# The recurrence's input product and three sums of squares go from VectorE to GpSimd

### What is the reference?

```python
def rms_norm(x, g):
    x32 = x.astype(jnp.float32)
    y = x32 * lax.rsqrt(jnp.mean(x32 * x32, axis=-1, keepdims=True) + EPS)
    return y.astype(x.dtype) * g
...
    a = jnp.exp(log_a)
    b = jnp.sqrt(-jnp.expm1(2.0 * log_a)) * (i * xb.astype(jnp.float32))
    _, hs = lax.associative_scan(_linear_combine, (a, b), axis=1)
    y = hs.astype(x.dtype) * jax.nn.silu(gate)
    return x + y @ w_out
```

### Which lines change?

The sums of squares of the normalisations 2, 3 and 4 go to GpSimd, in four operations of 128x512 (three) and 128x256 (one) in place of VectorE's three; that of normalisation 1 stays. The four products `lru_input` (128x768 each) go to GpSimd behind its squares a * a. VectorE's order in the recurrence is drawn closer together around that, with some low halves ahead of scans and gate products, and ScalarE converts the gated outputs (`y_up`) one half (groups 1 and 3) or two halves (group 2, now after `hi(40)`) later than before.

```diff
-POOL_SUMS = []
-DVE_SUMS = [1, 2, 3, 4]
+POOL_SUMS = [2, 3, 4]
+DVE_SUMS = [1]
...
@@ gpsimd
+            for g in range(LG):
+                pool.wait_ge(lru_s, g + 1)
+                pool.wait_ge(lru_bx, g + 1)
+                i3 = tiles(II + 3 * g, 3)
+                pool.tensor_tensor(i3, i3, tiles(RR + 3 * g, 3), ALU.mult).then_inc(lru_b, 1)
...
+            square_sums(2)
             pool.dma_start(fin_gain[:, :], I["final_norm_2"].rearrange("(o d) -> o d", o=1).to_broadcast([P, D]))\
                 .then_inc(fin_gain_in, 16)
+            square_sums(3)
             for h in range(NH):
                 normalise(NQ + h)
+            square_sums(4)
...
@@ scalar
             hi(35)
+            hi(36)
             y_up(1)
-            for n in range(36, 39):
+            for n in range(37, 41):
                 hi(n)
             y_up(2)
-            for n in range(39, 42):
-                hi(n)
+            hi(41)
+            hi(42)
             y_up(3)
-            hi(42)
             hi(43)
...
@@ vector
-            def lru_input(g):
-
-                dve.wait_ge(lru_s, g + 1)
-                dve.wait_ge(lru_bx, g + 1)
-                i3 = tiles(II + 3 * g, 3)
-                dve.tensor_tensor(i3, i3, tiles(RR + 3 * g, 3), ALU.mult).then_inc(lru_b, 1)
-
...
             lo(28)
-            lru_input(0)
             lru_scan(0)
             lo(29)
             lru_scan(1)
             lru_scan(2)
             lo(30)
-            lru_input(1)
+            lo(31)
             gated_h(0)
-            lo(31)
+            lo(32)
             gated_h_lo(0)
             lru_scan(3)
-            lo(32)
             lru_scan(4)
+            lo(33)
             lru_scan(5)
-            lo(33)
             gated_h(1)
-            lru_input(2)
...
```

More of the change, by code:

```diff
@@ L1771, in _ @@
             lo(30)
-            lru_input(1)
+            lo(31)
             gated_h(0)
-            lo(31)
+            lo(32)
             gated_h_lo(0)
             lru_scan(3)
-            lo(32)
             lru_scan(4)
+            lo(33)
             lru_scan(5)
-            lo(33)
             gated_h(1)
-            lru_input(2)
             lo(34)
             gated_h_lo(1)
+            lo(35)
             lru_scan(6)
-            lo(35)
             lru_scan(7)
+            lo(36)
             lru_scan(8)
-            lo(36)
+            lo(37)
             gated_h(2)
-            lru_input(3)
-            lo(37)
-            lru_scan(9)
             lo(38)
             gated_h_lo(2)
+            lo(39)
+            lru_scan(9)
             lru_scan(10)
-            lo(39)
+            lo(40)
             lru_scan(11)
             gated_h(3)
-            lo(40)
             lo(41)
```

### What does the profiler show before the change?

How to read it: one execution, slowest core, us unless ns; L and a number is a source line. 1 busy time by engine, 2 the same in 40 slices (tenths; PEclk the granted TensorE clock), 3 DMA queues, 4 the chain that set the end, 5 groups by cost and what they waited for, 6 DMA issues and landing times.

```text
span 809.0 us, 15016 instructions
## 1 busy us (share of the span) xinstructions
PE 796.4 (98%) x5557; PEld 728.5 (90%) x5557; DVE 572.6 (71%) x860; ACT 487.2 (60%) x763; POOL 89.4 (11%) x152
## 2 busy tenths in 40 slices
PE   8999999999999999999999999999999999999997
PEld 8999999988898888889998899988999888888885
DVE  5987897976687977786449655556587787877443
ACT  6779956886566655554346456655747565555343
POOL 9405100057400000000000012000000000000000
PEclk9999999999999999999999999999999999999999
DMA  8624565643355766665565545344546576665651
GB/s 266 203 93 127 166 204 183 184 139 97 105 183 156 209 185 204 184 184 196 186 181 174 171 132 163 106 146 155 163 152 181 166 227 186 181 191 181 198 181 53
DMA packets 101045, 136.31 MB, mean 169 GB/s; under 512 B 5064, under 2 KB 86400, under 8 KB 100992
## 3 DMA queue, kind: packets, MB, share of 16 engines
q1 hardware_dynamic: 99232, 133.23, 54.0%
q0 software_dynamic: 1600, 2.28, 1.0%
q10 hardware_dynamic: 160, 0.07, 0.0%
HBM read 134.51 MB, written 1.05 MB: 168 GB/s over the span
## 4 chain that ended last, share of the span: by engine, by line
PE 90%; DVE 5%; ACT 3%; issue 1%; DMA 0%; ACTq 0%; DVEq 0%
PE bank L528 40%; PE bank L597 17%; PE bank L594 10%; PE bank L536 8%; PE bank L641 7%; PE bank L592 2%; DVE w_lo L1535 2%; ACT w_hi L1055 1%; PE bank L825 1%; PE bank L845 1%; ACT arena L1055 1%; PE bank L838 1%; ACT acts L1055 1%; PE bank L1018 1%; DVE arena L1870 1%
## 5 line engine op out<-in xcount | busy, mean ns | idle before, releaser
L1535 DVE TENSOR_TENSOR w_lo<-stage,w_hi 128x1024 fp32r<-128x1024 f32 x249 | 303.2, 1224 | 156.6 <-ACT w_hi L1055 155.9
L528 PE MATMUL bank<-acts,w_hi 128*128 128x256 f32 (+1 forms) x1936 | 353.6, 285 | 2.1 <-DVE arena L1710 0.6
L1055 ACT ACTIVATE w_hi<-stage 128x1024 fp32r<-128x1024 f32 (+1 forms) x251 | 261.5, 1049 | 96.0 <-PE bank L528 48.5
L528 PEld LDWEIGHTS bank<-acts,w_hi 128*128 128x128 f32 x1936 | 301.2, 192 | 7.2 <-issue 4.3
L528 PE MATMUL bank<-acts,w_lo 128*128 128x256 f32 (+1 forms) x968 | 273.7, 283 | 0.0
L597 PE MATMUL bank<-acts,w_hi 128*128 128x512 f32 x616 | 217.6, 396 | 0.0
L594 PE MATMUL bank<-acts,w_lo 128*128 128x256 f32 x704 | 189.7, 280 | 0.0
L528 PEld LDWEIGHTS bank<-acts,w_lo 128*128 128x128 f32 x968 | 185.5, 192 | 0.0
L597 PEld LDWEIGHTS bank<-acts,w_hi 128*128 128x128 f32 x616 | 115.7, 188 | 25.5
L594 PEld LDWEIGHTS bank<-acts,w_lo 128*128 128x128 f32 x704 | 132.7, 188 | 3.6
L1055 ACT ACTIVATE arena<-bank 128x512 f32<-128x512 f32 (+1 forms) x79 | 44.1, 558 | 69.2 <-PE bank L597 46.4
(11 more groups left out here) (188 smaller groups left out, 686.3 us busy)
## 6 DMA issues: line engine op xcount, KB each, us to landing
stage<-ffn_w_gate SPq DMA_DIRECT2D x44, 512.0 KB, 4.4
stage<-ffn_w_up SPq DMA_DIRECT2D x44, 512.0 KB, 4.5
stage<-ffn_w_down SPq DMA_DIRECT2D x44, 512.0 KB, 3.6
stage<-w_in SPq DMA_DIRECT2D x40, 512.0 KB, 3.6
stage<-a_w_in SPq DMA_DIRECT2D x24, 512.0 KB, 4.6
stage<-b_w_in SPq DMA_DIRECT2D x16, 512.0 KB, 3.8
stage<-a_w_out SPq DMA_DIRECT2D x12, 512.0 KB, 3.6
stage<-b_w_out SPq DMA_DIRECT2D x8, 512.0 KB, 3.5
```

Of the source, the lines that this page charges most:

```text
L528: mm = pe.matmul(dst, w[:, slot, c:c + P], a[:, k, :] if isinstance(k, int) else a[:, bass.ds(k, 1), :], start=start and n == 0, stop=stop ...
L1055: return nc.scalar.activation(out_, in_, func, **kw)
L1535: dve.tensor_tensor(w_lo[:, n % RING, 0:w], src, w_hi[:, n % RING, 0:w].bitcast(F32), ALU.subtract)\
```

### How long did it take before?

| | |
|---|---|
| profiled execution, time | 810.75 us |
| its span | 809.0 us |
| TensorE busy | 796.4 us (98%) |
| VectorE busy | 572.6 us (71%) |
| ScalarE busy | 487.2 us (60%) |
| GpSimd busy | 89.4 us (11%) |
| share of TensorE in the chain that ended last | 90% |

### Faster or slower?

The kernel now needs 0.69% more time.

The kernel after takes 816.24 us (median, 816.18 to 816.63) against 810.66 us before: ratio 1.0069, 95% interval 1.0056 to 1.0083, slower by 5.6 us. The profiled execution took 816.22 us, its span is 814.4 us.

A forecast was written before the change was run, and what follows sets the result against it. The prediction took TensorE to bound the kernel where the change acts, and summed 810.7 + 3.3 (turns) + 0.6 (third normalisation's sum) + 0.1 (later conversion) - 0.5 (VectorE's relief) = 814.2 us, range 811.6 to 816.2.

The forecast's parts named there:

- VectorE's relief: Recurrence: four products of 0.95 us and three sums of about 2.3 us leave VectorE; at most a few tenths come back.
- The engines take turns: Recurrence, low halves 28 to 30: GpSimd products of 1.47 us alternate with VectorE's operations; TensorE waits 3.3 us.
- The sum of the third normalisation: Third normalisation: GpSimd's sum ends near 439.5 us, TensorE wants it at 438.88 us; costs 0.6 us.
- The later conversion of the gated outputs: At one product half: converting the gated outputs later costs 0.1 to 0.2 us.
- The strongest case for the other side: Recurrence: GpSimd's four products land in VectorE's pauses, not before low halves; TensorE never waits, time 810.5 us.

### Why the direction was right and the size was not

The change made the kernel slower because GpSimd's four 128x768 products, moved into the recurrence, and VectorE's operations on two tensors stop each other. TensorE works through the weights in halves of 128x1024 and waits, for each, until VectorE has subtracted its low part (a low half). Low halves that took 1.2 us took 2.5 to 2.8 us beside the products, scans between them were stretched in the same way (0.69 to 2.34 us), TensorE waited three times, and that cost 4.2 us of 5.6. With the four products alone put back on VectorE the kernel took 812.27 us against 816.24 us. With the kernel before left as it was and four sums of the same size added on GpSimd, for which nothing waits, it took 817.88 us against 810.60 us; with fills of about the same length, which read nothing, 810.54 us.

The Trainium skill states this in "SBUF — State Buffer", section "SBUF: two separate sides": VectorE and GpSimd share a pair of ports, held for a whole instruction, "the other fully blocks", for a VectorE operation with two inputs in SBUF only against a GpSimd operation that reads. The runs agree: 1.23 us became 2.46 us beside products, and stayed 1.23 us beside fills.

The forecast was 814.2 us (811.6 to 816.2), 3.5 us of loss; 816.24 us lies just outside the range. Point by point:

- *VectorE's relief, 0.5 us taken off the sum for work that leaves VectorE.* This step failed. The forecast said itself that TensorE waited for none of this work and that at most a few tenths come back; no run shows the 0.5 us. TensorE's old waits are the same after the change, within 0.1 us, and nothing came back.
- *The engines take turns, and TensorE is 3.3 us late after three low halves.* Right in mechanism, mis-sized: 4.2 us, the largest error of the sum. The order of turns was as forecast, but each turn took 0.1 to 0.2 us longer than the bare durations added up: the low halves ended at 92.4, 97.4 and 101.3 us, not 92.2, 96.9 and 100.75, which is 0.6 us at the third. TensorE also wanted the third half at 97.31 us, not at the 97.45 us worked out from the chain. The rest is TensorE's restarts: it began up to 0.15 us after a low half had ended, and its first two products behind a stop took 0.47 to 0.50 us in place of 0.40.
- *The sum of the third normalisation is 0.6 us late on GpSimd, the other two have room.* Right in place, mis-sized: with the sums alone moved the kernel took 811.68 us, 1.1 us more than before. There GpSimd's sum ended at 439.53 us, close to the 439.5 us forecast; but TensorE had wanted it at 438.72 us, not 438.88, and lost some more at its restart, where the first four products took 0.61 in place of 0.50 us.
- *The later conversion of the gated outputs costs 0.1 to 0.2 us at one product half.* Right in place, mis-sized: 0.3 us. The sum used the lower end, 0.1 us.
- *The strongest case for the other side, products that land in VectorE's pauses,* did not come about: VectorE had a pause of 0.3 us there and the products needed 5.9 us.

The terms as measured, 4.2 + 1.1 + 0.3, are the 5.6 us. The miss of 2.1 us came from the sum: three terms too small, by 0.9, 0.5 and 0.2 us, and 0.5 us that was not there, all in the same direction.

### What carries over to other kernels?

Before moving an elementwise operation from VectorE to GpSimd, look in the trace for a VectorE operation on two tensors that overlaps a reading GpSimd operation, and compare its duration with that of one alone; if it is longer by the overlap, the move lends no second engine but puts a slower one in the same queue. Then ask which transfer between engines has the least slack there: here 0.4 to 0.6 us for a low half (two of them ended at 91.12 and 93.83 us, and TensorE began on them at 91.55 and 94.43 us), less than one turn of 1.47 us. Read such a slack from TensorE's own rows: the starts worked out from the profile's chain were 0.14 us later and made it look larger. Work that only writes could stand on GpSimd here at no cost: the kernel with four fills added took 810.54 us.

### What did the runs show that was not expected?

- A long wait of TensorE can cost more than itself. In the kernel with four sums added on GpSimd, TensorE had no work for 4.24 us; behind that the granted clock was 0.50 (1.2 GHz) for some 3 us, about 1.5 us lost. After the wait of 1.77 us in the changed kernel it stayed at 1.00.
- A moved operation can raise the busy time of the engine that it left: VectorE's went from 572.6 to 577.1 us with 13 instructions less, since standing still counts as busy: a low half beside a product shows as 2.46 us of work in place of 1.23.
- GpSimd is slower at the product by less than a factor of two: 1.47 us for 128x768 undisturbed against 0.95 us on VectorE, 1.55 times. The Trainium skill, "GPSIMD Engine Reference", section "8. Key points", says that VectorE is about twice as fast at elementwise work; here the measured ratio decides.
